# Two half transfers for each weight block of a two-layer decoder trunk

## The edit

Each block's transfer is issued as two, each with half of the block's k-tiles of all 128 partitions (4 KB per partition, or 3 KB), into the same buffer and onto the same semaphore. Consumers wait for both.

```diff
 RING, SPLIT, ADA_RING = 5, 4, 6
+PARTS = 2
...
         def wait_loaded(eng, b):
-            eng.wait_ge(w_loaded[w_slot[b]], 16 * w_count[b])
+            eng.wait_ge(w_loaded[w_slot[b]], 16 * PARTS * w_count[b])
...
-                sp.dma_start(WS[w_slot[b]][:, 0:kt], weights[offsets[b]:offsets[b + 1]]
-                             .rearrange("(p k n) -> p k n", p=P, k=kt)).then_inc(w_loaded[w_slot[b]], 16)
+                stream = weights[offsets[b]:offsets[b + 1]].rearrange("(p k n) -> p k n", p=P, k=kt)
+                for part in range(PARTS):
+                    ks = slice(part * kt // PARTS, (part + 1) * kt // PARTS)
+                    sp.dma_start(WS[w_slot[b]][:, ks], stream[:, ks]).then_inc(w_loaded[w_slot[b]], 16)
```

## The program it belongs to

```python
for l in range(DEPTH):                                   # 2 layers, D = 1024, FFN = 2816
    mod = (c_act @ ada_w[l] + ada_b[l])[:, None, :]      # ada_w: 1024 x 6144
    sh1, sc1, g1, sh2, sc2, g2 = jnp.split(mod, 6, axis=-1)
    h = rms_norm(x, norm1_w[l]) * (1 + sc1) + sh1
    proj = h @ w_in[l]
    q, k, v, z, gates = jnp.split(proj, [Q_END, K_END, V_END, Z_END], axis=-1)
    ...
    y_attn = sliding_window_attention(q, k, v, attn_sinks[l])
    y_sgu = spatial_gating(gelu(z), sgu_ln_w[l], sgu_ln_b[l], sgu_w[l], sgu_b[l])
    gate_a, gate_b = jnp.split(jax.nn.sigmoid(gates), 2, axis=-1)
    merged = gate_a * (y_sgu @ proj_a[l]) + gate_b * (y_attn @ proj_b[l])
    x = x + g1 * (merged @ w_out[l])
    h2 = rms_norm(x, norm2_w[l]) * (1 + sc2) + sh2
    x = x + g2 * conv_ffn(h2, ffn_w_gate[l], ffn_w_up[l], ffn_conv_w[l], ffn_conv_b[l], ffn_w_down[l])
return rms_norm(x, final_norm_w)
```

## Baseline

| what | value |
|---|---|
| time, median of 3 runs | 682.17 us (680.85 to 683.27) |
| span of the profiled execution (slowest core) | 679.7 us |
| spans of the eight cores | 665.9 to 679.7 us |
| PE busy | 578.0 us, 85% |
| DVE busy | 411.2 us, 60% |
| ACT busy | 230.7 us, 34% |
| weights' queue: bytes, share of 16 engines | 195.89 MB, 87.3% |
| chain that ended last | PE 77%, DMA 7%, issue 7%, DVE 4%, SPq 3% |
| `WS` transfers of 1024 KB | 126, median 12.6 us from issue to landing |
| `ADA` transfers of 512 KB | 96, median 13.2 us |

### Profiler output for the unedited kernel

How to read it: one execution, slowest core, us unless ns; L and a number is a source line. 1 busy time by engine, 2 the same in 40 slices (tenths; PEclk the granted TensorE clock), 3 DMA queues, 4 the chain that set the end, 5 groups by cost and what they waited for, 6 DMA issues and landing times.

```text
span 679.7 us, 14604 instructions; the slowest of 8 cores (665.9 to 679.7 us)
## 1 busy us (share of the span) xinstructions
PE 578.0 (85%) x6220; PEld 548.2 (81%) x6220; DVE 411.2 (60%) x907; ACT 230.7 (34%) x481; POOL 15.8 (2%) x30
## 2 busy tenths in 40 slices
PE   0429999999999999499999989959969857698895
PEld 0229999988889999399999979959958656688785
DVE  2788747788768454788888779977245401242212
ACT  1436121134322001466766374355122300122211
POOL 0000001021000000000000100000001000000000
PEclk9959999999999999789999989978999998888999
DMA  8999999987899999448787999999699999979950
GB/s 228 340 348 301 339 286 342 332 270 254 248 333 337 339 326 324 179 143 256 254 253 230 274 339 349 324 335 360 192 319 334 334 357 302 344 264 337 336 238 16
DMA packets 36096, 197.38 MB, mean 290 GB/s; under 512 B 5056, under 2 KB 5440, under 8 KB 19520
## 3 DMA queue, kind: packets, MB, share of 16 engines
q1 hardware_dynamic: 35600, 195.89, 87.3%
q10 hardware_dynamic: 432, 0.56, 0.4%
HBM read 196.18 MB, written 0.26 MB: 289 GB/s over the span
## 4 chain that ended last, share of the span: by engine, by line
PE 77%; DMA 7%; issue 7%; DVE 4%; SPq 3%; ACT 1%; ACTq 0%; DVEq 0%
PE PS L660 32%; PE PS L640 14%; DMA WS<-weights 7%; PE PS L641 6%; PE PS L678 6%; SPq L515 3%; PE PS L586 3%; PE PS L745 3%; PE PS L744 3%; PE PS L746 3%; PE PS L757 2%; PE PS L613 2%; DVE WL L976 1%; PE PS L597 1%; PE PS L731 1%
## 5 line engine op out<-in xcount | busy, mean ns | idle before, releaser
L660 PE MATMUL PS<-HF,WS 128*64 128x66 f32 (+1 forms) x2240 | 151.9, 253 | 15.5 <-issue 12.8
L660 PEld LDWEIGHTS PS<-HF,WS 128*64 128x64 f32 (+1 forms) x2240 | 143.4, 154 | 26.5 <-issue 24.3
L986 DVE CUSTOM_DVE_ANT_0 ADA<-ADA,COND 128x1024 f32<-128x1024 f32 x80 | 95.8, 1222 | 34.1 <-DMA ADA<-ada 34.1
L802 ACT ACTIVATE WH<-WS 128x2048 fp32r<-128x2048 f32 (+1 forms) x44 | 82.3, 1875 | 92.4 <-DMA WS<-weights 92.3
L640 PE MATMUL PS<-H,WH 128*128 128x392 f32 x352 | 105.2, 370 | 4.2 <-DVE H L1050 4.2
L976 DVE TENSOR_TENSOR WL<-WS,WH 128x2048 fp32r<-128x2048 f32 (+1 forms) x44 | 98.1, 2236 | 0.1
L641 PE MATMUL PS<-H,WL 128*128 128x196 f32 x352 | 90.1, 256 | 0.0
L640 PEld LDWEIGHTS PS<-H,WH 128*128 128x128 f32 x352 | 67.7, 192 | 4.6 <-issue 4.6
L641 PEld LDWEIGHTS PS<-H,WL 128*128 128x128 f32 x352 | 68.9, 196 | 0.0
L640 PE MATMUL PS<-FF,WH 128*128 128x388 f32 x176 | 52.4, 369 | 3.3 <-issue 3.3
L895 ACT ACTIVATE SM<-SM,NMX 128x257 f32<-128x257 f32 (+2 forms) x48 | 22.6, 471 | 91.8 <-DVE NMX L1253 91.8
(11 more groups left out here) (131 smaller groups left out, 792.8 us busy)
## 6 DMA issues: line engine op xcount, KB each, us to landing
WS<-weights SPq DMA_DIRECT2D x126, 1024.0 KB, 12.6
ADA<-ada SPq DMA_DIRECT2D x96, 512.0 KB, 13.2
WS<-weights SPq DMA_DIRECT2D x8, 768.0 KB, 13.8
LN<-ln SPq DMA_DIRECT2D x2, 1024.0 KB, 16.2
X<-x SPq DMA_DIRECT2D x1, 1296.0 KB, 19.0
MIXW<-mixw SPq DMA_DIRECT2D x2, 512.0 KB, 15.1
MIXB<-mixb SPq DMA_DIRECT2D x1, 784.0 KB, 12.4
CST<-consts SPq DMA_DIRECT2D x1, 768.0 KB, 28.4
```

What stands on the lines that cost most here:

```text
L660: ins = mm(PS[p0:p0 + width, 2 * u.slot + j, 0:n], WS[w_slot[b]][:, k, c:c + width], src[:, done + k, c0:c0 + n], start=done + k == 0, sto ...
L802: A(WH[:, piece(b), 0:kt], WS[w_slot[b]][:, 0:kt], ACT.Copy).then_inc(w_hi, 1)
L986: v.tensor_tensor_reduce(tile, tile, COND[:], 1.0, 0.0, ALU.mult, ALU.add, accum_out=ADA_SUM[:, n:n + 1]).then_inc(ada_sum, 1)
```

## Timing with the edit

Change in run time: +1.8%.

The change makes the kernel slower: 695.5 us (694.44 to 697.79) against 682.42 us (680.85 to 683.27) for the kernel before in the same measurement, a ratio of 1.0185 with a 95% interval of 1.0153 to 1.0217, or 13 us. Some executions of any of these kernels fall into a slower state with a lower granted clock on some cores; the ratios use the other executions alone, while the times given are medians of all, so a ratio can differ a little from that of two times.

A forecast was written before the change was run, and what follows sets the result against it. The prediction took TensorE to bound the kernel on average, with the weights' queue close behind. Its sum was 682.2 us before, plus 1.5 for issues, minus 4 for shorter gaps, about 680 us, range 669 to 689.

The forecast's parts named there:

- Per byte nothing is lost: On the weights' queue, 4 KB packets were claimed to cost nothing per byte: 345 GB/s, against 340 with mostly 8 KB.
- The issues cost about 1.5 us: On SyncE, 134 added issues at 0.33 to 0.58 us each would show only in three long waits, about 1.5 us.
- Shorter packets shorten TensorE's unexplained gaps, 4 us: In layer 1, 13 TensorE gaps totalling 23.8 us, if instruction fetches queued behind weight packets, could shrink, gaining 4 us.
- The slower way, 693 us: half rows 8 KB apart move worse: From 470 to 660 us, 320 in place of 340 GB/s would add 6%, giving 693 us; chance of slower 0.25.
- The queue is close behind TensorE, so its cost per byte matters: From 520 to 560 us the weights' queue is 98.6% busy, so cost per byte matters as well as per issue.

## Afterwards

### Why the prediction was wrong

The prediction said 680 us, between 669 and 689, with 0.38 for faster; the kernel took 695.5 us.

**The main cause.** Each half transfer reads 4 KB of every partition's row and skips the next 4 KB, and in layer 0 half rows 8 KB apart in HBM come at a lower rate. On one chip the change took 701.31 us and the kernel before 691.57 us; with half a row of unread padding, so that the half rows lay 12 KB apart, the very same transfers and packets took 692.86 us, and with each half contiguous 693.52 us. Two transfers per block, with 8 KB packets, measured 1.0008 times the kernel before, and one transfer with 4 KB packets 1.0017: neither the issues nor the packet size makes the loss. What in the memory is slower for rows at that distance was not shown.

**Per byte nothing is lost.** This step failed, and the sum has no term for it. It took the rate of the ada tiles (the 512 KB tiles of the modulation's weights), 345 GB/s in 4 KB packets, for that of the half blocks. But an ada tile is contiguous, 512 KB in one piece, and a half block isn't. In layer 0, from 300 to 400 us, the queue moved 293 GB/s while busy with the change (median of the cores), against 307 with half rows 12 KB apart and 316 with contiguous halves. From 400 to 440 us, at a full queue, it was 315.5 against 324.5 and 325 GB/s. The loss isn't even over layer 0: from 229 to 259 us the medians with the change and with half rows 12 KB apart were both 319.5 GB/s. The last matmul of layer 0 started at 459.9 us with the change and at 449.1 us with contiguous halves, 10.8 us apart. Short packets by themselves weren't free per byte either: in layer 1, from 520 to 560 us, the queue moved 335 and 337 GB/s while busy in two kernels with whole rows and 322 to 328 GB/s in every kernel with 4 KB packets, contiguous or not. But that cost no time that shows.

**The issues cost about 1.5 us.** Not contradicted. The price of one more issue, put at 0.33 to 0.58 us, was somewhat low: two issues occupied SyncE for 1.02 us in place of 0.33 us, so the second took 0.69 us. The kernel with twice the transfers but whole rows measured 1.0008 (0.9966 to 1.0051), which is too wide to tell 1.5 us from nothing. About 0.5% remains when both halvings come together, contiguous (1.0046 and 1.0058 in two batches); it was not taken apart further.

**Shorter packets shorten TensorE's unexplained gaps, 4 us.** This failed. From 480 to 660 us there were 13 such gaps with 26.2 us after, against 13 with 23.8 us before. Whether they are instruction fetches was not shown.

**The slower way, 693 us: half rows 8 KB apart move worse.** The right mechanism, with too small a chance, 0.25 for everything slower, and in the wrong place. It was priced in layer 1, 470 to 660 us, at 320 in place of 340 GB/s. The queue did slow down there by nearly that much, but by the packets' length and not by the distance: 325 GB/s with half rows 8 KB apart, 322 with 12 KB and 324 with contiguous halves. And little of it was felt: the change in layer 1 alone measured 1.0029 (0.9986 to 1.0072), in layer 0 alone 1.0149 (1.0081 to 1.0217), and the median core was 10.5 us late at layer 0's last matmul and 10.4 us late at the end. That 693 us lies near the measured 695.5 us is luck.

**The queue is close behind TensorE, so its cost per byte matters.** This held, but in layer 0 and not in the stretch that the prediction named. In the kernel before, the queue was 99 to 101% busy on every core from 229 to 259 us and from 400 to 440 us, beside a busy TensorE, and in layer 0 the weights share it with the ada tiles. Waits for transfers, 7% of the chain or about 48 us before, were 12% after, 5% of it for the untouched ada tiles. In layer 1 a queue that was 98% busy or more from 520 to 560 us became slower with no loss that shows.

The Trainium skill's page "DMA: Bandwidth & Descriptors", section "Latency and other measured facts", tells of copies between HBM tensors whose rate falls with a row pitch at large powers of two, from 207 GB/s at 512 KiB to 103 GB/s at 4 MiB, and is back at 214 GB/s when the 4 MiB pitch gets 4 KiB of padding; it calls its explanation an inference. By that rule, padding or a contiguous layout is the remedy, and the runs here agree in kind: 4 KB more per row took the change from 701.31 to 692.86 us, and contiguous halves to 693.52 us, at a pitch of only 8 KB and with a far smaller loss.

The same page's section "Bandwidth" advises transfers of at least 1 MiB, beside figures for transfers issued from GpSimd. Here, issued from SyncE, whole-row transfers of 512 KB measured 1.0008 times the kernel with 1 MB transfers, which differs from what this would suggest. The queue held several at a time: they took a median of 10.9 us from issue to landing, while 512 KB at 335 GB/s are 1.6 us.

### What to carry to other kernels

When a transfer is cut, look at what each part reads: cutting a row that was contiguous in HBM leaves rows with gaps, and it is worth storing the parts contiguously, or at another pitch, before judging the cut. Price a transfer by another one only if both read the same pattern, not merely the same packet size. And where a queue is near 100% busy beside a busy engine, a few per cent of its rate can be exposed, whatever share of the chain it holds now: here they cost some 10 us in layer 0 and nothing that shows in layer 1, and making the change in one layer alone told the two apart.

### What was not expected of the hardware

The distance between rows in HBM alone moved the time by 1.2% (701.31 against 692.86 us) with the same bytes, packets and transfers, in kernels that read 4 KB of a row at a time. It isn't any gap between the rows that costs, since 4 KB rows 12 KB apart were as fast as contiguous ones, and not any distance of a power of two, since whole 8 KB rows 16 KB apart (every second partition's row) measured 1.0008 times the kernel before. Nor does 8 KB cost everywhere: in layer 1, where no ada tiles are left in the queue, half rows 8 KB apart came at 325 GB/s while the queue was busy, as fast as contiguous ones at 324. The cores felt it unequally: from 400 to 440 us, with the queue full, the change's cores ran between 307 and 328 GB/s, those of the kernel with rows 12 KB apart between 323 and 327, and the metric is the slowest core.
